# A two-level SSM scan with a table of powers, and expert block rows through DRAM by indirect transfers

### What does this kernel compute?

```python
def _scan_combine(e1, e2):
    return (e1[0] * e2[0], e2[0] * e1[1] + e2[1])

def _diag_scan(u, a_bar, b_bar, s0, reverse):
    ...
    bu = jnp.einsum('blgh,gph->blgp', u.astype(jnp.complex64), b_bar)
    a_cum, s = lax.associative_scan(_scan_combine, (a, bu), reverse=reverse, axis=1)
    ...

def _moe_swiglu(h, w_router, b_router, wg, wu, wd):
    ...
    top_v, top_i = lax.top_k(logits, TOP_K)
    top_w = jax.nn.softmax(top_v, axis=-1)
    gates = jnp.sum(jax.nn.one_hot(top_i, N_EXPERTS) * top_w[..., None], axis=-2)
    for e in range(N_EXPERTS):
        y = y + gates[:, e:e + 1] * _swiglu(hf, wg[e], wu[e], wd[e])
```

### What does the change do?

The recurrence is computed on two levels. Chunk powers 1 to 8 of the transition are tabled on GpSimd (14 operations). Then seven steps advance eight segments of eight chunks at once (128x512 elements), seven steps carry the segment ends (128x64), and seven steps add the carried ends to the chunks within seven segments (128x448). ScalarE's first attention output of the layer now waits for the end of the scan, since the table lies in its buffer.

The block rows go through DRAM. Ahead of the loop two DRAM tensors are filled (14 pieces of 512 KB, in nine transfers), and each token's normalised row is written to its two block slots by four indirect transfers. A turn loads the next block's rows (512 KB) and turns them by eight transposes, and stores its output rows (512 KB). After the loop four indirect transfers fetch each token's two output rows, which VectorE weights and adds. The first block is still picked by a product, and its pick matrix is now made ahead of the plan of blocks.

```diff
-MOE_USES = (1, 1, 7, 5, 4, 4, 4, 4)
+MOE_USES = (1, 1, 5, 4, 4, 3, 4, 3)
...
+            def turn_rows(i):
+                pe.wait_ge(xb_landed, 16 * (i + 1))
+                for half in range(2):
+                    b = 3 - half
+                    banks.begin(pe, ("ga", half), b, i, MOE_USES[b])
+                    for k in range(4):
+                        kk = 4 * half + k
+                        ins = nc.tensor.transpose(bank(b)[:, k * P:(k + 1) * P], XB[:, kk * P:(kk + 1) * P], EYE)
+                    banks.end(ins, ("ga", half), MOE_FULLS[b])
...
                     product("g", c)
-                    if c == 0:
-                        scatter("back", i, i)
-                    if c == 2:
...
                 turn_hidden(NEC - 1)
-                gather("ga", i)
+                turn_rows(i)
                 down(NEC - 1)
...
+                    if t == toks(l)[0]:
+                        act.wait_ge(scan_done, l + 1)
...
+                    act.wait_ge(x_stored, 16 * (done + 1))
                     for nb in range(2):
                         banks.release(nc.scalar.activation(YE[:, nb * 512:(nb + 1) * 512], banks_t[nb][:, :], ACT.Copy), ("ye0", nb))
+                    act.dma_start(yrows[bass.ds(done, 1)].rearrange("b p d -> (b p) d"), YE[:, :]).then_inc(x_stored, 16)
...
+                            act.wait_ge(h_scattered, 64)
+                            act.dma_start(XB[:, :], hrows[bass.ds(i + 2, 1)].rearrange("b p d -> (b p) d")).then_inc(xb_landed, 16)
...
+                    act.wait_ge(h_filled, 16 * 9)
                     act.wait_ge(plan_ready, 1)
...
-                    if c == 0:
-                        add_block("back", i)
-                    if c == 1:
-                        picks(PICKG, i, gated_ready, gates=True)
-                        picks(PICK, i + 1, pick_ready)
...
                     block_in("ga0")
+                    destinations()
...
-                    add_block("back_last", blocks - 1)
+                    for t in range(2):
+                        dve.wait_ge(yg_landed[t], 32)
+                        chain(V_.tensor_scalar(YA[:, t, :], YG[t][:, 0, :], RW[:, t, 6:7], None, ALU.mult))
+                        V_.scalar_tensor_tensor(YA[:, t, :], YG[t][:, 1, :], RW[:, t, 7:8], YA[:, t, :], ALU.mult, ALU.add).then_inc(summed, 1)
...
-                for c in range(1, C - 1):
-                    state, nxt = S[:, :, :, c], S[:, :, :, c + 1]
...
+                wide = lambda z, k: z.unsqueeze(3).broadcast_to([P, 2, G, k])
+                for c in range(1, 8):
+                    state = S[:, :, :, c - 1::8]
+                    n = advance(S[:, :, :, c::8], wide(A8[:, 0, :, :], 8), wide(A8[:, 1, :, :], 8), state, state[:, ::-1, :, :],
+                                RW8[:, 0, :, :, :], RW8[:, 1, :, :, :], n)
+                for b in range(1, 8):
+                    state = S[:, :, :, 8 * b - 1]
+                    n = advance(S[:, :, :, 8 * b + 7], AP8[:, 7, 0:1, :].broadcast_to([P, 2, G]), AP8[:, 7, 1:3, :], state,
+                                state[:, ::-1, :], RT[:, 0, :, :], RT[:, 1, :, :], n)
+                for c in range(7):
+                    state = S[:, :, :, 7:56:8]
+                    n = advance(S[:, :, :, 8 + c::8], wide(AP8[:, c, 0:1, :].broadcast_to([P, 2, G]), 7), wide(AP8[:, c, 1:3, :], 7),
+                                state, state[:, ::-1, :, :], RW8[:, 0, :, :, 0:7], RW8[:, 1, :, :, 0:7], n)
+                pool.nop().then_inc(scan_done, 1)
...
+                        for b in range(2, MAXB + 2, 2):
+                            w = min(2, MAXB + 2 - b)
+                            pool.dma_start(hrows[b:b + w].rearrange("b p d -> (b p) d"), a["x"][0, 0:w * P, :]).then_inc(h_filled, 16)
+                        for b in range(NE + 1, MAXB + 1):
+                            pool.dma_start(yrows[b], a["x"][0, 0:P, :]).then_inc(h_filled, 16)
+            pool.wait_ge(dest_ready, 1)
+            pool.wait_ge(h_filled, 16 * 9)
+            for t in range(2):
+                for j in range(2):
+                    pool.indirect_dma_start(hrows.rearrange("b p d -> (b p) d"),
+                                            bass.IndirectOffsetOnAxis(ap=DESTI[:, t, j:j + 1], axis=0), YA[:, 2 + t, :], None).then_inc(h_scattered, 16)
+            pool.wait_ge(h_scattered, 64)
+            pool.wait_ge(y_all, 1)
+            for t in range(2):
+                for j in range(2):
+                    pool.indirect_dma_start(YG[t][:, j, :], None, yrows.rearrange("b p d -> (b p) d"),
+                                            bass.IndirectOffsetOnAxis(ap=DESTI[:, t, j:j + 1], axis=0)).then_inc(yg_landed[t], 16)
```

More of the change, by code:

```diff
@@ L199 @@
 ER = 7
-MOE_USES = (1, 1, 7, 5, 4, 4, 4, 4)
-MOE_FULLS = (1, 0, 7, 5, 0, 1, 0, 1)
+MOE_USES = (1, 1, 5, 4, 4, 3, 4, 3)
+MOE_FULLS = (1, 0, 5, 4, 0, 0, 0, 0)
 def moe_order():
@@ L261, in build_program @@
         MI = sb("chunk_mats", [P, 3, 4, P], F, r_ht + 12288 + 11520)
+        AP8 = sb("chunk_powers", [P, 8, 3, G], F, r_ot + 8192)
+        RW8 = sb("scan_tmp", [P, 2, 2, G, 8], F, r_ot + 8192 + 3072)
         REV = sb("reversal", [P, 2, G, 16], F, r_ht + 12288)
@@ L285, in build_program @@
         PICK = sb("pick", [P, 2, P], F, r_qk + 1536)
[L286 to L293, removed]
+        SEL = sb("selected", [P, 2, NE], F, r_qk + 2560)
+        RANK = sb("rank", [P, 3, NE], F, r_qk + 2624)
+        OV = sb("overflow", [P, 4, NE], F, r_qk + 2720)
+        ROW = sb("row_of", [P, 2, NE], F, r_qk + 2848)
+        PLAN = sb("plan_f", [P, 16], F, r_qk + 2912)
+        PLANI = sb("plan", [P, 16], I32, r_qk + 2976)
+        DEST = sb("dest_f", [P, 2, 2], F, r_qk + 3040)
+        DESTI = sb("dest", [P, 2, 2], I32, r_qk + 3072)
+        SLOT0 = sb("slot_of", [P, 2], F, r_qk + 3104)
+        XB = sb("block_rows", [P, D], F, r_qk + 8192)
+        YG = [sb(f"token_out{t}", [P, 2, D], F, (r_ot + 8192, r_uy)[t]) for t in range(2)]
         UP = sb("u_grouped", [P, H, T, H], F, r_ot)
@@ L375, in build_program @@
         xscr = nc.dram_tensor("x_scratch", [N, D], F).ap()
+        hrows = nc.dram_tensor("block_in_rows", [MAXB + 2, P, D], F).ap()
+        yrows = nc.dram_tensor("block_out_rows", [MAXB + 1, P, D], F).ap()
         def sem(name):
@@ L402, in build_program @@
         prep_done, gp_ready, v_fwd = sem("prep_done"), sem("in_pre"), sem("v_fwd")
-        rec_done = sem("recurrence")
+        rec_done, scan_done = sem("recurrence"), sem("scan_done")
         h_ready, kb_copied, mi_loaded = sem("read_mats"), sem("kb_copied"), [sem(f"mi_loaded{i}") for i in range(3)]
@@ L411, in build_program @@
         ld_tab, sel_ready, plan_ready = sem("ld_moe_consts"), sem("selected"), sem("plan_ready")
-        pick_ready, gated_ready = sem("pick_ready"), sem("gated_ready")
+        pick_ready, dest_ready, h_filled, h_scattered = (sem(n) for n in ("pick_ready", "dest_ready", "h_filled", "h_scattered"))
+        xb_landed, y_all, yg_landed, summed = sem("xb_landed"), sem("y_all"), [sem(f"yg_landed{t}") for t in range(2)], sem("y_summed")
         xc_hi, xc_ready = sem("xc_hi"), sem("xc_ready")
@@ L857, in ffn, with pick_rows @@
                                     banks.end(ins, key)
-            def gather(name, i=None):
-                pe.wait_ge(pick_ready, 1 if i is None else i + 2)
+            def pick_rows():
+                pe.wait_ge(pick_ready, 1)
                 for half in range(2):
                     b = 3 - half
-                    banks.begin(pe, (name, half), b, i, MOE_USES[b])
+                    banks.begin(pe, ("ga0", half), b, None, MOE_USES[b])
                     for k in range(4):
@@ L869, in gather @@
                                                    PICK[:, t, :], start=t == 0, stop=t == 1)
[L870 to L882, removed]
+                    banks.end(ins, ("ga0", half), 0)
+            def turn_rows(i):
[7 more added lines that the diff above has]
+                    banks.end(ins, ("ga", half), MOE_FULLS[b])
             def block_turn(i):
@@ L973, in router @@
                 banks.end(ins, "rank")
+                pick_rows()
                 for nb in (1, 0):
                     banks.begin(pe, ("ye0", nb), nb, None, MOE_USES[nb])
-                    ins = nc.tensor.matmul(bank(nb)[:, :], PUT[:, 0, :], YA[:, 2, nb * 512:(nb + 1) * 512],
+                    ins = nc.tensor.matmul(bank(nb)[:, :], PICK[:, 0, :], YA[:, 2, nb * 512:(nb + 1) * 512],
                                            start=True, stop=True)
                 banks.end(ins, ("ye0", 0), MOE_FULLS[0])
-                gather("ga0")
             for l in range(L):
@@ L1000, in _ @@
                         block_turn(i)
-                    scatter("back_last", blocks - 1, blocks)
         @block.scalar
@@ L1329, in block_out @@
                                       ("ye0", nb))
+                    for nb in range(2):
+                        banks.released(act, ("ye0", nb), done)
```

(96 more changed lines are left out.)

7 lines of the change are left out of this document (removed).

### What does the profiler show before the change?

One profiled execution on the slowest core, in us unless ns is written; L12 is line 12 of the kernel. 1 busy time (PEld: TensorE's weight loads), 2 busy tenths in 40 slices (PEclk: granted clock), 3 DMA queues, 4 the chain that ended last, 5 costly groups with the idle time before them and its releaser, 6 DMA issues.

```text
span 2525.6 us, 30375 instructions
## 1 busy us (share of the span) xinstructions
PE 2178.9 (86%) x11239; PEld 1751.9 (69%) x11239; DVE 1614.9 (64%) x1900; ACT 1161.9 (46%) x1134; POOL 283.1 (11%) x604
## 2 busy tenths in 40 slices
PE   4989966686999999589747569999999999999997
PEld 1657746575777877558546458888888888888885
DVE  3473365245355445564443468888888888888887
ACT  2223241324222222323413327777777777777775
POOL 2005830011000000004840100000000000000000
PEclk9979997897999999789867769999999999999998
DMA  8555201353322222267014439999999999999993
GB/s 265 194 206 204 92 1 45 111 179 82 103 67 85 99 85 99 71 213 240 28 30 140 167 111 364 336 365 335 362 336 363 335 371 328 371 327 371 328 372 121
DMA packets 247896, 524.32 MB, mean 208 GB/s; under 512 B 13352, under 2 KB 66432, under 8 KB 247808
## 3 DMA queue, kind: packets, MB, share of 16 engines
q1 hardware_dynamic: 231968, 487.69, 54.3%
q0 software_dynamic: 6736, 20.72, 2.8%
q10 hardware_dynamic: 9104, 14.72, 1.7%
HBM read 505.75 MB, written 13.14 MB: 205 GB/s over the span
## 4 chain that ended last, share of the span: by engine, by line
PE 69%; DVE 11%; ACT 5%; POOL 5%; issue 4%; DMA 4%; SPq 2%; DVEq 0%; ACTq 0%; POOLq 0%
PE bank L451 59%; DMA raw<-in_w_mod 2%; ACT split L1032 2%; PE bank L483 2%; SPq L2203 2%; PE bank L880 1%; DVE split L1412 1%; POOL recur_tmp L2111 1%; POOL ssm_state L2113 1%; POOL recur_tmp L2108 1%; POOL recur_tmp L2109 1%; PE bank L713 1%; PE bank L909 1%; DVE block_in_f L1890 1%; DVE norm_tmp L1579 1%
## 5 line engine op out<-in xcount | busy, mean ns | idle before, releaser
L1412 DVE TENSOR_TENSOR split<-raw,split 128x2048 fp32r<-128x2048 f32 x221 | 506.0, 2296 | 357.2 <-ACT split L1032 357.0
L451 PE MATMUL bank<-split,block_in 128*128 128x512 f32 x2688 | 639.0, 394 | 8.2 <-DVE block_in L1417 8.2
L451 PEld LDWEIGHTS bank<-split,block_in 128*128 128x128 f32 x2688 | 502.0, 188 | 118.0 <-issue 14.7
L1032 ACT ACTIVATE split<-raw 128x2048 fp32r<-128x2048 f32 x221 | 423.1, 1915 | 246.7 <-PE bank L451 239.0
L451 PE MATMUL bank<-HT,split 128*128 128x512 f32 (+1 forms) x1824 | 382.7, 372 | 7.4 <-DVE HT L1417 3.7
L451 PEld LDWEIGHTS bank<-HT,split 128*128 128x128 f32 x1824 | 322.1, 192 | 65.7 <-DVE HT L1417 4.1
L451 PE MATMUL bank<-split,block_hidden 128*128 128x512 f32 x1344 | 314.7, 390 | 0.0
L451 PEld LDWEIGHTS bank<-split,block_hidden 128*128 128x128 f32 x1344 | 251.7, 188 | 51.9
L451 PE MATMUL bank<-split,HT 128*128 128x512 f32 (+1 forms) x816 | 177.7, 380 | 30.1 <-DVE HT L1417 25.2
L451 PEld LDWEIGHTS bank<-split,HT 128*128 128x128 f32 x816 | 146.5, 200 | 63.3 <-DVE HT L1417 26.2
L451 PE MATMUL bank<-split,hidden 128*128 128x512 f32 x528 | 130.8, 406 | 16.2 <-DVE YA L1867 15.4
(11 more groups left out here) (330 smaller groups left out, 2363.2 us busy)
## 6 DMA issues: line engine op xcount, KB each, us to landing
raw<-in_w_exp_up SPq DMA_DIRECT2D x56, 1024.0 KB, 5.6
raw<-in_w_mod SPq DMA_DIRECT2D x48, 1024.0 KB, 6.6
raw<-in_w_exp_down SPq DMA_DIRECT2D x48, 1024.0 KB, 5.9
raw<-in_w_exp_gate SPq DMA_DIRECT2D x40, 1024.0 KB, 5.8
raw<-in_w_in SPq DMA_DIRECT2D x26, 1024.0 KB, 5.1
exp_small<-in_w_exp_gate SPq DMA_DIRECT2D x24, 1024.0 KB, 6.4
exp_tok<-in_w_exp_gate SPq DMA_DIRECT2D x24, 1024.0 KB, 5.8
exp_x<-in_w_exp_up SPq DMA_DIRECT2D x24, 1024.0 KB, 7.2
```

Source lines behind the costliest of these rows:

```text
L451: ins = nc.tensor.matmul(outp, lhs(x, w), rhs(x, w), start=start and j == 0, stop=stop and j == 2)
L1032: nc.scalar.activation(split[:, slot, 0, :], src, ACT.Copy).then_inc(w_round, 1)
L1412: V_.tensor_tensor(split[:, slot, 1, :], src, split[:, slot, 0, :].bitcast(F), ALU.subtract).then_inc(w_split, 1)
```

### How fast was the old version?

| what | value |
|---|---|
| time, median of 3 runs | 2527.07 us (2525.0 to 2529.9) |
| profiled execution: its own time / its span | 2528.34 us / 2525.6 us |
| busy: TensorE, VectorE, ScalarE, GpSimd | 2178.9, 1614.9, 1161.9, 283.1 us |
| granted TensorE clock, mean | 0.92 |
| moved by DMA | 524.32 MB |
| first read-out of the second layer's SSM begins | 1293 us |
| first product of the first block | 1493.33 us |
| one turn of the loop (eight in all) | 126 us |
| last down product ends, last instruction ends | 2503, 2522.4 us |
| DMA of 1 MB from a DRAM scratch to SBUF (y_tok) | 5.1 us, issue to landing |

### Did it help?

Change in run time: -0.34%.

The changed kernel takes 2519.05 us (median of 12 runs, 2511.73 to 2524.09), the kernel before 2528.03 us (12 runs): the ratio is 0.9966, 95% interval 0.9955 to 0.9977. That is faster by about 9 us, where 42 us were forecast. The profiled execution took 2520.75 us, its span is 2518.9 us.

The account below looks back on a forecast made before the run. It took the lag matrices to bind the second layer's read-out and TensorE, with DMA near share 1.0, the expert loop: 2527 - 13 - 28 - 7 + 7 = 2486 us, range 2466 to 2510.

Parts of the forecast that it names:

- the SSM half of the change: Second layer's recurrence on GpSimd: it ends before 1277 us, the lag matrices then bind the read-out, 13 us saved.
- The scan's own length: Recurrence on GpSimd: 0.8 to 1.3 us per wide operation, 60 to 90 us in all, against 123.
- the failing step: Second layer's read-out: lag matrices still issued from 1272.61 us, so it could start near 1280 instead of 1293.
- The scatter of the turn: Expert loop, TensorE: the scatter's 3.59 us per block goes.
- The gather of the turn: Expert loop: the 3.99 us gather becomes eight transposes, about 1.2 us; the chain behind stays, only 0.6 us idle counted.
- DMA as the floor of the turn: Expert loop: 1 MB more per block; share 1.0 at 371 GB/s gives 121.5 us, so 122.3 taken, 28 us saved.
- The earlier pick: Ahead of the loop: the first block's pick no longer waits for the plan, 10 us sooner.
- the filling of the DRAM rows: Ahead of the loop: 7.3 MB between DRAM tensors holds ScalarE and may take some back, leaving 7 us saved.
- the stall of 35 us on its way to 2535: First block's split stalled by a fill until about 1530, with DMA saturated and blocks at 126 us or above; slower: 0.04.
- The tail: Behind the loop: last rows stored, then fetched by four indirect transfers in place of the scatter, 7 us lost.

### Why was the prediction wrong?

The forecast was 2486 us (2466 to 2510); 2519 were measured. The main cause of the small gain is that the SSM half of the change, credited with 13 us, costs time: with the SSM half undone and the expert half kept the kernel took 2513 us at a ratio of 0.9924, against 0.9966 for the whole change. In the traces, the second layer's read-out of the states comes 4.4 us later behind the scan's start, where 13 us less were forecast: that is 17 us of the 34 that are missing (41 us less were forecast, the two spans differ by 6.7). The second cause is that a turn of the expert loop fell by 1.2 us, not by 3.7, 14 us in all.

**The scan's own length.** The prediction put a wide GpSimd operation at 0.8 to 1.3 us, from a copy of 1,024 elements in 1.04 us, and the scan at 60 to 90 us. That is a copy with one input; the scan's operations have two. Beside no weight split they take mostly 1.15 to 1.52 us with 448 or 512 elements, and 3.3 to 3.6 us where a 2.3 us weight split of VectorE holds them; the scan took 105.9 us. By itself this would have left the forecast as it is, which needed the scan's end before 1277 us, 111 us behind the scan's start. It counts through the wait told next: in the kernel before, the attention's first output was due 84.7 us behind the scan's start, so a scan of 60 to 85 us would have held nothing. The Trainium skill, "GPSIMD Engine Reference", section 3.1, gives about 2.6 cycles per element for a two-input operation; by it a 512-element one would be an estimated 1.1 us plus dispatch. The trace agrees: 1.28 us for 512 elements and 0.32 for 64, 2.1 ns per element.

**The wait that came with it (the failing step).** The prediction took the attention to end where it ended before, so that the lag matrices, issued at 1272.61 us, would allow a read-out near 1280 us. That they would bind was right, and the read-out does come about 7 us behind the first of them (6.9). When they come was wrong: the first is issued 124.9 us behind the scan's start, not 106.5 as before. The power table lies in the attention output's buffer, and ScalarE now waits for the end of the scan ahead of the attention's first output. In the second layer it stood there for 15.74 us. The last attention output came 114.0 us after the scan's start, for 95.3 before, and the lag matrices wait for the attention. With that wait taken away, and the scan's temporaries in another buffer, the output came at 100.9 us, the read-out 8 us earlier, and the time fell to 2511 us, a ratio of 0.9925. The wait is in the diff, and the prediction never set the end of the scan against the time at which the first output is due. In the first layer the first output comes 120.9 us after the scan's start, behind the scan's 105; in the second it is due at 90.0 us, as the kernel without the wait shows.

**The neighbour that it slows.** This was not in the prediction at all, and it would have taken most of the 13 us without the wait too. While wide GpSimd operations run, most of VectorE's operations on SBUF wait for their end: 664 ns for 184 on 128x2 elements, 1007 for 530 on 128x512. With the wait taken away the attention still ends 5.6 us later than before (6.9 later than with the old recurrence), and the operations behind it that make the read matrices, 1.41 to 1.76 us each for 0.69, cost about 5 us more: together they leave a gain of 3.7 us at the read-out. In the changed kernel both lie hidden behind the wait, since the scan is over before the first output. The Trainium skill, "SBUF — State Buffer", section "Who interferes with whom", has the two engines share a port pair under an exclusive lock that is held for a whole instruction, and has VectorE contend for it with two inputs in SBUF or in a two-port mode, but not in a reduction. The trace agrees: a 128x2 operation with two inputs lasts 1.25 us and ends 0.03 us behind GpSimd's, the reduction out of PSUM keeps its 1.22 us, and the reciprocal, with one input, its 0.17. Beside narrow GpSimd operations both sides wait too, but for a short time: in the kernel before, VectorE's two-input operations on 128x512 elements took up to 0.73 us for 0.69 alone, and GpSimd's of 0.35 us took 0.65 to 0.80.

**The scatter of the turn.** The prediction credited its 3.59 us in full and got about 1.0. Behind a block's first product ScalarE runs a table load, the output copies, now also the issue of the store, another table load, and the weight roundings, and VectorE the splits; the third product of the block starts 13.4 us behind the first, when its weights are split, in the changed kernel and in both that vary the seam. Before, TensorE reached it 14.4 us behind the first (8.7 us to the second, 5.7 for that), with the scatter in between, and the split of its weights ended at 13.2 us: the scatter hid that chain, and its removal uncovered it. The additions of the scatter's output, 2.5 us of VectorE that stood ahead of that split, went too, but the rounding of the same weights on ScalarE now starts 0.95 us later, behind the issue of the store, so the chain did not get shorter. The store issued from another engine was not tried.

**The gather of the turn.** Here the mechanism was right: the prediction said that a chain of hidden transpose, splits, eviction and rounding stays and credited only 0.6 us. It was 0.0: 10.48 us for 10.49. With each transpose done four times over, 3.90 us on TensorE, the time did not change beyond its uncertainty (2518 us, a ratio of 0.9958); with half the eviction left out, 1.27 us, a turn fell by as much and the kernel to 2511 us.

**DMA as the floor of the turn.** The prediction held the turn at 122.3 us because the row transfers add 1 MB at a share near 1.0 (eight times 3.7 us are 29.6; it wrote 28). The turn never got that far down. The run with half the eviction moved 365 GB/s at a share of 0.99, with a turn of 123.6 us. Whether a shorter turn meets a DMA limit was not tried.

**Ahead of the loop and behind it.** The earlier pick gave 13.0 us instead of 10. The fear that the filling of the DRAM rows would hold ScalarE there, 3 us of the sum and the stall of 35 us on its way to 2535, was a misread branch: GpSimd issues the fill in the first layer, from 633.4 us. The tail cost 9.3 us for 7, since each of the four indirect transfers takes GpSimd about 1 us to issue, 0.3 us apart.

Sum of the terms: +4.4 for -13, -13.0 for -7, -13.8 for -28, +9.3 for +7, +1.2, and +5.2 ahead of the second layer's scan, which scatters by 6 us from trace to trace and whose cause, beside about 3 us in the first layer that go with the wide scan, stays open.

### What carries over to other kernels?

When an engine off the main path is to get faster, look at what its new buffers overlap: a wait for "scan done" ahead of the neighbour's output took back more than the scan gained. Wide operations on GpSimd were not free beside VectorE; price them by what VectorE does in that stretch. When TensorE is 99% busy, removed work counts only down to the next chain beneath it: measure the distance between the two products that frame the removed one and find what else must happen between them.

### What did the runs show of the hardware?

An operation of VectorE on 256 elements in all can last 1.25 us, because a GpSimd operation is running. VectorE's reciprocal on the same 256 elements, with one input, is not held. A granted clock of 0.87 behind 3.3 us of idle in a busy loop came in four of seven turns and cost nothing: turns with the clock at 1.00 took the same 124.8 us, with a wait of 1.2 us for split weights in its place. An indirect transfer of 512 KB costs GpSimd about 0.95 us to issue when it gathers and 0.96 to 1.92 us when it scatters, and the last of four gathers landed 5.3 us after it was put out.
